# Norm scratch in two halves of 256 tokens, and token input staged in eight transfers, in an eight-core decoder trunk

## Chip, cores and metric

The kernel runs on the 8 cores of one Trainium2 chip, one launch, the same program on every core. The metric is the device time of the slowest core in microseconds (us). The work is split by batch: each core takes one prompt of 2048 tokens and 16 sample tokens, so the cores don't exchange data.

## What is computed

A trunk of four layers over hidden size 1024. Each layer normalises, mixes, adds, normalises again, attends into 256 memory tokens, adds. The two mixers are long; what the change touches is the norm ahead of each mixer and each attention (8 norms in all) and the loading of `x_prompt`.

```python
def rms_norm(x, g):
    xf = x.astype(jnp.float32)
    y = xf * lax.rsqrt(jnp.mean(xf * xf, axis=-1, keepdims=True) + EPS)
    return (y * g.astype(jnp.float32)).astype(x.dtype)

for i in range(DEPTH):                      # DEPTH = 4
    hp = rms_norm(xp, norm_mix_g[i]); hs = rms_norm(xs, norm_mix_g[i])
    ...                                     # even i: pooling + spatial gating; odd i: short convolution
    xp = xp + op; xs = xs + os_
    kp, vp = memory_kv(mem_prompt, norm_mem_g[i], w_k[i], w_v[i])
    xp = xp + cross_attend(rms_norm(xp, norm_xattn_g[i]), kp, vp, w_q[i], w_o[i])
    xs = xs + cross_attend(rms_norm(xs, norm_xattn_g[i]), cache_mem_k[i], cache_mem_v[i], w_q[i], w_o[i])
y_prompt = rms_norm(xp, norm_final_g)
```

## The kernel before, in words

Activations lie transposed, features on the partitions: `XP` (fp32, 8 chunks of 128 features by 2064 tokens) holds the residual, `H` (bf16) the normed input of a stage. Tokens are cut into five blocks `BLK`: four of 512 and one of 16 (the samples). A weight of 128 columns is multiplied with a block as 8 matmuls of 128x512 that add up in one of the eight PSUM banks (`PSA`); `proj` does this for the five blocks in turn and takes its bank from `next_acc`, which goes round all eight.

**Order.** A small recorder (`Prog`) appends each operation to the list of its engine in the order in which the Python code stands, and adds semaphore waits from keys: a reader waits for the last writer of a key, a writer for its last writer and its readers. Nothing is reordered: what stands later in the code stands later on its engine. `P.group("pe", ...)` is one such entry of several matmuls. All instructions are issued at L169 of the profile (the replay loop), so rows are told apart by tile names, and not by lines.

**The norm** (`rms_norm_fm`). For each block: ScalarE (ACT) squares all 8 chunks into the bf16 scratch `TB` in one instruction; TensorE (PE) multiplies them with a matrix of ones, 8 matmuls into bank 4, so that each partition holds the sum; ACT turns that into `RS` = exp(-0.5 ln(mean + eps)) in two instructions; VectorE (DVE) writes `H` = `XP` * gain * `RS`, 8 instructions. One scratch serves all blocks: the square writes the keys `TBALL` (all of `TB`), the logarithm writes `RS`, and bank 4 is the only bank.

**Around a norm.** On PE the five groups of a norm stand behind the last output projection (`out_proj`, whose results DVE adds to `XP`) and ahead of all projections that read `H`. After a norm in front of an even layer's mixer the first PE work is `e1_a(0)`, which writes banks 4 and 5; after the others it is a `proj`, whose bank is that of `next_acc`.

**The input.** `x_prompt` comes in four transfers of 2 MB (512 tokens each) from the SP queue into `xstage`, which is `TT` rows 0 and 1 together (keys `TK[0]`, `TK[1]`). After each, PE transposes 32 pieces of 128x128 in fp32, and DVE and ACT in turn copy 8 results of 128x512 into `XP`. The next transfer is issued when PE has read the whole of `xstage`. Behind them on the SP queue stand the samples (`OST`) and the memory tokens (`TT` row 2), and behind the transposes on PE the keys and values of layer 0.

Of the kernel before, what the change touches and what calls it, by code (L numbers as in the profile page):

```python
# [171 lines left out]
def build_program():  # L172
# [29 lines left out]
    with ExitStack() as st:  # L202
# [112 lines left out]
        def proj(wv, wkey, col0, nk, src, srckey, evac, blks=range(5)):  # L315
            for bi in blks:
# [7 lines left out]
                P.group("pe", fns, reads=[wkey] + [(srckey, kc, bi) for kc in range(nk)], writes=psk(b))  # L324
                evac(bi, b, n)

        def rms_norm_fm(gbase, dst, dstkey, fp32_out=False):
            for bi in range(5):
                t0, n = BLK[bi]
                P.op("act", I("activation", out=TBf[:, 0:8 * n].rearrange("p (k n) -> p k n", k=8),  # L330
                                                               in_=XP[:, :, t0:t0 + n], func=AF.Square),
                     reads=[("XP", kc, bi) for kc in range(8)], writes=[TBALL])
                fns = [I("matmul", PSA[:, 4, 0:n], lhsT=onesb[:], rhs=TBf[:, kc * n:(kc + 1) * n],
                                                     start=(kc == 0), stop=(kc == 7)) for kc in range(8)]
                P.group("pe", fns, reads=[TBALL, "onesb"], writes=psk(4))
                P.op("act", I("activation", out=RS[:, 0:n], in_=PSA[:, 4, 0:n], func=AF.Ln,
                                                        bias=EPSC[:, 0:1], scale=1.0 / D),
                     reads=psk(4) + ["EPSC"], writes=["RS"])
                P.op("act", I("activation", out=RS[:, 0:n], in_=RS[:, 0:n], func=AF.Exp, scale=-0.5),
                     reads=["RS"], writes=["RS"])  # L340
                for kc in range(8):
                    P.op("dve", I("scalar_tensor_tensor", 
                        out=dst(kc, t0, n), in0=XP[:, kc, t0:t0 + n], scalar=gcol(gbase + kc),
                        in1=RS[:, 0:n], op0=ALU.mult, op1=ALU.mult),
                        reads=[("XP", kc, bi), "RS", "GV"], writes=[(dstkey, kc, bi)])

        EPSC = sb("EPSC", [128, 1], F32)
        P.op("pool", I("memset", EPSC[:], EPS), writes=["EPSC"])
# [15 lines left out]
                    fc = pr * 2 + jj  # L364
                    proj(wv, wkey, jj * 128, 8, src, srckey, resid_add(fc))

        xstage = TT[:, 0:2, :].rearrange("p a b -> p (a b)")[:, 0:4096].rearrange("p (a b) -> p a b", a=4)
        for q4 in range(4):
            P.dma("sp", I("dma_start", 
                out=xstage, in_=xp_d[q4 * 512:(q4 + 1) * 512, :].rearrange("(t p) f -> p t f", p=128)),  # L370
                writes=[TK[0], TK[1]])
            for kc in range(8):
                b = next_acc()
                fns = [I("transpose", out=PSA[:, b, t * 128:(t + 1) * 128],
                                                              in_=xstage[:, t, kc * 128:(kc + 1) * 128],
                                                              identity=ident[:]) for t in range(4)]
                P.group("pe", fns, reads=[TK[0], TK[1], "ident"], writes=psk(b))
                eng = "act" if kc % 2 else "dve"
                if eng == "act":
                    P.op("act", I("activation", out=XP[:, kc, q4 * 512:(q4 + 1) * 512],  # L380
                                                                         in_=PSA[:, b, :], func=AF.Copy),
                         reads=psk(b), writes=[("XP", kc, q4)])
                else:
                    P.op("dve", I("tensor_copy", out=XP[:, kc, q4 * 512:(q4 + 1) * 512],
                                                                          in_=PSA[:, b, :]),
                         reads=psk(b), writes=[("XP", kc, q4)])
        P.dma("sp", I("dma_start", out=OST[0:16, :], in_=xs_d), writes=["OST"])
        b = next_acc()
        P.group("pe", [I("transpose", out=PSA[:, b, kc * 16:(kc + 1) * 16],
# [376 lines left out]
        def attention(i):  # L766
# [37 lines left out]
            for bi in range(4):  # L804
                t0 = BLK[bi][0]
                for h in range(4):
                    s = n_it
                    par = s % 2
                    n_it += 1
                    ksb, vsb = kvb[par][0], kvb[par][1]  # L810
                    P.dma("pool", I("dma_start", out=ksb, in_=ck_d[i, s].rearrange("(a p) c -> p a c", p=128)),
                          writes=[TK[par][0]])
                    P.dma("pool", I("dma_start", out=vsb, in_=cv_d[i, s].rearrange("(a p) c -> p a c", p=128)),
                          writes=[TK[par][1]])
                    for mt in range(2):
                        P.group("pe", [I("matmul", PSA[:, mt, :], lhsT=KT[:, 2 * h + dcc, mt * 128:(mt + 1) * 128],
                                         rhs=YA[:, 2 * h + dcc, t0:t0 + 512], start=(dcc == 0), stop=(dcc == 1))
                                       for dcc in range(2)],
                                reads=["KT", ("YA", 2 * h, bi), ("YA", 2 * h + 1, bi)], writes=psk(mt))
                    for hf in range(2):  # L820
                        P.op("pe", I("matmul", PSA[:, 2 + hf, :], lhsT=SEL[:, s, :], rhs=QS[:, hf * 512:(hf + 1) * 512],
                                     start=True, stop=True), reads=["SEL", "OST"], writes=psk(2 + hf))
                    if s > 0:
                        sample_pv(s - 1)
                    P.op("act", I("activation", out=ex, in_=PSA[:, 0:2, :], func=AF.Exp), reads=psk(0, 1), writes=[EXK])
                    for hf in range(2):
                        for mt in range(2):
                            for hh in range(2):
                                hd = hf * 2 + hh
                                P.op("dve", I("scalar_tensor_tensor", out=TB[:, 0, 0:256],  # L830
                                              in0=ksb[:, mt, hd * 256:(hd + 1) * 256], scalar=1.0,
                                              in1=PSA[:, 2 + hf, hh * 256:hh * 256 + 256], op0=ALU.mult, op1=ALU.mult,
                                              accum_out=SC[:, s, mt, hd:hd + 1]),
                                     reads=[TK[par][0]] + psk(2 + hf), writes=[("TB", 0, 0), ("SC", s)])
                    P.group("pe", [I("matmul", PSA[:, 4, :], lhsT=onesb[:], rhs=ex[:, mt, :],
                                     start=(mt == 0), stop=(mt == 1)) for mt in range(2)],
                            reads=[EXK, "onesb"], writes=psk(4))
                    for dcc in range(2):
                        P.group("pe", [I("matmul", PSA[:, 6 + dcc, :], lhsT=VM[:, mt, (2 * h + dcc) * 128:(2 * h + dcc + 1) * 128],
                                         rhs=ex[:, mt, :], start=(mt == 0), stop=(mt == 1)) for mt in range(2)],  # L840
                                reads=[EXK, "VM"], writes=psk(6 + dcc))
                    P.op("act", I("activation", out=RS[:], in_=PSA[:, 4, :], func=AF.Ln), reads=psk(4), writes=["RS"])
                    P.op("act", I("activation", out=RS[:], in_=RS[:], func=AF.Exp, scale=-1.0), reads=["RS"], writes=["RS"])
                    for dcc in range(2):
                        P.op("dve", I("tensor_tensor", out=YA[:, 2 * h + dcc, t0:t0 + 512],
                                                                           in0=PSA[:, 6 + dcc, :], in1=RS[:], op=ALU.mult),
                             reads=psk(6 + dcc) + ["RS"], writes=[("YA", 2 * h + dcc, bi)])
# [36 lines left out]
        for bi in range(5):  # L884
# [5 lines left out]
                                                          start=(kc == 0), stop=(kc == 7)) for kc in range(8)],  # L890
                    reads=[TBALL, "onesb"], writes=psk(4))
            P.op("act", I("activation", out=RS[:, 0:n], in_=PSA[:, 4, 0:n], func=AF.Ln,
                                                    bias=EPSC[:, 0:1], scale=1.0 / D), reads=psk(4) + ["EPSC"], writes=["RS"])
            P.op("act", I("activation", out=RS[:, 0:n], in_=RS[:, 0:n], func=AF.Exp, scale=-0.5), reads=["RS"], writes=["RS"])
            for kc in range(8):
                P.op("dve", I("scalar_tensor_tensor", 
                    out=yst[:, kc, 0:n], in0=XP[:, kc, t0:t0 + n], scalar=gcol(112 + kc), in1=RS[:, 0:n],
                    op0=ALU.mult, op1=ALU.mult), reads=[("XP", kc, bi), "RS", "GV"], writes=[TK[0], TK[1]])
# [62 lines left out]
```

How the kernel before makes its waits and increments, by code:

```python
            def body(eng):  # L150
                for waits, fn, sig in self.ops[e]:
                    for k, v in waits:
                        eng.wait_ge(semh[k], v)
                    if fn is None:
                        continue
                    ins = fn(eng)
                    if sig is not None:
                        if sig[0] == "eng":
                            ins.then_inc(semh[sig[1]], 1)
                        else:
                            ins.then_inc(semh[sig], 16)
```

## Time and profile before

| | |
|---|---|
| median of the 2 timed runs | 3662.1 us (3658.24 to 3665.96) |
| the profiled execution: time | 3648.88 us |
| its span, slowest core | 3647.4 us (cores 3631.6 to 3647.4) |
| PE busy | 3125.6 us, 86% of the span, 17289 matmuls |
| DVE busy | 1671.0 us, 46% |
| ACT busy | 901.6 us, 25% |
| granted TensorE clock, mean of the core | 0.907 (1 is 2.4 GHz, 0.5 is 1.2 GHz) |

The span runs from the first to the last instruction of the slowest core. A busy share is a mean over stages that have different limits, so a stage has to be looked at by its own rows: the timeline gives start, duration, engine, operation and, in brackets, how long the engine had stood idle and what ended that.

### The profile page before, as it was taken

To read this page: it belongs to the slowest core of one execution; us is meant where nothing else is said; L and a number is where in the kernel's file an instruction comes from. 1 tells how busy PE (TensorE), PEld (TensorE's weight loads), DVE (VectorE), ACT (ScalarE), POOL (GpSimd) and SP (SyncE) were. 2 spreads that over 40 slices of the span, in tenths; PEclk is the share of its full clock that TensorE was granted. 3 is DMA by queue.
4 is the path that set the end of the run, shared out by engine and by line. 5 is a ranking of instruction groups with operands and counts; after the bars stand their busy time and mean duration, and the time that the engine had idled before them with its cause. 6 is when DMAs were issued, how large, how long until landed. Compare 5 with 4: busy or idle time off the path is not lost.

```text
span 3647.4 us, 49519 instructions; the slowest of 8 cores (3631.6 to 3647.4 us)
## 1 busy us (share of the span) xinstructions
PE 3125.6 (86%) x17289; PEld 1553.2 (43%) x17592; DVE 1671.0 (46%) x3338; ACT 901.6 (25%) x1476; POOL 276.7 (8%) x349
## 2 busy tenths in 40 slices
PE   3489998788799999978869999888779999997883
PEld 2364444334344444433437444333434444443333
DVE  1263365263445444435445346526344444542653
ACT  1331030432222022133223102133132202214312
POOL 0000000011000000001100000002100000000100
PEclk7689999878899999987879999987889999998796
DMA  4503233186322323326751222319713232231832
GB/s 129 105 13 47 31 38 50 29 127 100 56 35 36 42 29 47 41 43 106 100 109 25 38 34 34 54 23 147 101 35 43 28 47 35 35 43 29 133 53 93
DMA packets 258105, 213.71 MB, mean 59 GB/s; under 512 B 6708, under 2 KB 216908, under 8 KB 257706
## 3 DMA queue, kind: packets, MB, share of 16 engines
q0 software_dynamic: 244992, 173.04, 34.8%
q1 hardware_dynamic: 12874, 37.50, 3.1%
q8 instruction: 149, 2.44, 0.3%
q14 instruction: 90, 0.74, 0.1%
HBM read 366.00 MB, written 19.62 MB: 106 GB/s over the span
## 4 chain that ended last, share of the span: by engine, by line
PE 80%; DVE 7%; ACT 5%; DMA 4%; issue 4%; DVEq 0%; another core or an unknown queue 0%; SPq 0%; ACTq 0%; POOL 0%; POOLq 0%
PE PSA L169 80%; DVE TB L169 3%; DVE TT L169 3%; ACT TB L169 3%; ACT RS L169 1%; DMA TT<-xp 1%; DVE H L169 1%; DMA WB<-w_o 1%; ACT TT L169 1%; DMA TT<-ck 0%; ACT L169 0%; DMA WB<-w_v 0%; DMA yp<-TT 0%; DMA TT<-spool 0%; DVE YA L169 0%
## 5 line engine op out<-in xcount | busy, mean ns | idle before, releaser
L169 PE MATMUL PSA<-H,WB 128*128 128x512 bf16 (+1 forms) x8530 | 1590.7, 343 | 20.0 <-DVE YA L169 6.9
L169 PEld LDWEIGHTS PSA<-H,WB 128*128 128x128 bf16 x8704 | 741.6, 98 | 863.7 <-issue 28.2
L169 PE MATMUL PSA<-YA,WB 128*128 128x512 bf16 (+1 forms) x3753 | 683.8, 338 | 18.8 <-DVE VST L169 8.2
L169 PEld LDWEIGHTS PSA<-YA,WB 128*128 128x128 bf16 x3840 | 322.2, 98 | 380.9 <-issue 21.1
L169 DVE TENSOR_TENSOR XP<-PSA,XP 128x512 f32<-128x512 f32 (+1 forms) x480 | 272.9, 586 | 398.7 <-PE PSA L169 398.7
L169 ACT ACTIVATE TT<-PSA 128x512 f32<-128x512 f32 (+3 forms) x339 | 190.0, 560 | 880.9 <-PE PSA L169 769.4
L169 DVE SCALAR_TENSOR_TENSOR TB<-TT,PSA 128x256 bf16<-128x256 bf16 x512 | 215.6, 421 | 315.0 <-PE PSA L169 260.1
L169 DVE TENSOR_TENSOR TT<-PSA,TT 128x512 f32<-128x512 f32 (+1 forms) x320 | 188.3, 588 | 364.7 <-PE PSA L169 331.5
L169 PE MATMUL PSA<-TB,onesb 128*128 128x512 bf16 (+1 forms) x452 | 166.7, 512 | 191.9 <-ACT TB L169 175.4
L169 ACT ACTIVATE YA<-PSA 128x512 bf16<-128x512 f32 (+1 forms) x368 | 192.0, 543 | 452.4 <-PE PSA L169 450.1
L169 DVE SCALAR_TENSOR_TENSOR H<-XP,GV,RS 128x512 bf16<-128x512 f32 (+1 forms) x320 | 182.6, 643 | 126.7 <-ACT RS L169 126.7
L169 ACT ACTIVATE TB<-XP 128x4096 bf16<-128x4096 f32 (+1 forms) x45 | 132.4, 2943 | 369.0 <-DVE XP L169 369.0
L169 DVE SCALAR_TENSOR_TENSOR TT<-TT,GV 128x2048 f32<-128x2048 f32 (+1 forms) x96 | 158.0, 1646 | 83.8 <-ACT TT L169 76.7
L169 PE MATMUL PSA<-ident,TT 128*128 128x128 f32 (+3 forms) x402 | 74.8, 358 | 132.0 <-DVE TT L169 43.3
L169 ACT ACTIVATE TB<-PSA 128x512 bf16<-128x512 f32 (+2 forms) x144 | 104.6, 740 | 245.2 <-PE PSA L169 245.2
L169 PEld LDWEIGHTS PSA<-TB,onesb 128*128 128x128 bf16 x488 | 47.0, 120 | 266.0 <-issue 262.6
L169 PE MATMUL PSA<-ES,TT 128*128 128x1 bf16 x1024 | 97.4, 164 | 68.2 <-ACT ES L169 1.1
L169 PE MATMUL PSA<-WB,H 128*128 128x256 bf16 (+1 forms) x1216 | 145.3, 278 | 10.7 <-ACT RS L169 10.7
L169 PEld LDWEIGHTS PSA<-WB,H 128*128 128x128 bf16 (+1 forms) x1216 | 116.9, 98 | 34.2 <-issue 17.6
L169 PEld LDWEIGHTS PSA<-ident,TT 128*128 128x128 f32 (+3 forms) x402 | 66.5, 192 | 140.1 <-issue 139.4
L169 POOL DMA_DIRECT2D WB<-w_in_c x64 | 56.0, 874 | 899.9 <-PE PSA L169 899.9
L169 DVE TENSOR_TENSOR TT<-TT 128x2048 f32<-128x2048 f32 x40 | 91.7, 2293 | 68.4 <-ACT TT L169 65.9
(103 smaller groups left out, 1820.4 us busy)
## 6 DMA issues: line engine op xcount, KB each, us to landing
TT<-ck POOLq DMA_DIRECT2D x64, 512.0 KB, 7.9
TT<-cv POOLq DMA_DIRECT2D x64, 512.0 KB, 6.8
WB<-w_in_c POOLq DMA_DIRECT2D x64, 512.0 KB, 5.9
WB<-w_in_ab POOLq DMA_DIRECT2D x40, 512.0 KB, 5.7
WB<-w_k POOLq DMA_DIRECT2D x16, 512.0 KB, 12.2
TT<-xp SPq DMA_DIRECT2D x4, 2048.0 KB, 8.6
WB<-w_v POOLq DMA_DIRECT2D x16, 512.0 KB, 10.1
WB<-w_out_ab POOLq DMA_DIRECT2D x16, 512.0 KB, 5.3
```

Of the source, the lines that this page charges most:

```text
L169: return lambda e: getattr(e, method)(*args, **kw)
```

## The change

In `rms_norm_fm` each block of 512 tokens is taken as two slices of 256, nine slices per norm with the 16 samples. A counter `nrm["k"]` runs through all norms, and its parity `p` chooses one half of `TB` (keys `SQK[p]`), one half of `RS` (`RSK[p]`) and bank 4 or 5. The order of the operations in a slice is that of a block before. The counter advances by nine per norm, so the four mixer norms begin and end with `p = 0` and the four attention norms with `p = 1`. Where `RS` is used elsewhere (attention core, final norm) the key becomes both halves; nothing else changes there. The input comes in eight transfers of 1 MB that go in turn to `TT` row 0 and row 1, each with its own key; each is followed by 16 transposes and 8 copies of 128x256.

```diff
         def rms_norm_fm(gbase, dst, dstkey, fp32_out=False):
             for bi in range(5):
-                t0, n = BLK[bi]
-                P.op("act", I("activation", out=TBf[:, 0:8 * n].rearrange("p (k n) -> p k n", k=8),
-                                                               in_=XP[:, :, t0:t0 + n], func=AF.Square),
-                     reads=[("XP", kc, bi) for kc in range(8)], writes=[TBALL])
-                fns = [I("matmul", PSA[:, 4, 0:n], lhsT=onesb[:], rhs=TBf[:, kc * n:(kc + 1) * n],
-                                                     start=(kc == 0), stop=(kc == 7)) for kc in range(8)]
-                P.group("pe", fns, reads=[TBALL, "onesb"], writes=psk(4))
...
+                t0b, nb = BLK[bi]
+                for t0 in range(t0b, t0b + nb, 256):
+                    n = min(256, t0b + nb - t0)
+                    p = nrm["k"] % 2
+                    nrm["k"] += 1
+                    sq = TBf[:, p * 2048:p * 2048 + 8 * n].rearrange("p (k n) -> p k n", k=8)
+                    rs = RS[:, p * 256:p * 256 + n]
+                    P.op("act", I("activation", out=sq, in_=XP[:, :, t0:t0 + n], func=AF.Square),
+                         reads=[("XP", kc, bi) for kc in range(8)], writes=[SQK[p]])
+                    P.group("pe", [I("matmul", PSA[:, 4 + p, 0:n], lhsT=onesb[:], rhs=sq[:, kc, :],
+                                     start=(kc == 0), stop=(kc == 7)) for kc in range(8)],
+                            reads=[SQK[p], "onesb"], writes=psk(4 + p))
+                    P.op("act", I("activation", out=rs, in_=PSA[:, 4 + p, 0:n], func=AF.Ln, bias=EPSC[:, 0:1], scale=1.0 / D),
+                         reads=psk(4 + p) + ["EPSC"], writes=[RSK[p]])
+                    P.op("act", I("activation", out=rs, in_=rs, func=AF.Exp, scale=-0.5), reads=[RSK[p]], writes=[RSK[p]])
+                    for kc in range(8):
+                        P.op("dve", I("scalar_tensor_tensor", out=dst(kc, t0, n), in0=XP[:, kc, t0:t0 + n],
+                                      scalar=gcol(gbase + kc), in1=rs, op0=ALU.mult, op1=ALU.mult),
+                             reads=[("XP", kc, bi), RSK[p], "GV"], writes=[(dstkey, kc, bi)])
...
-        for q4 in range(4):
-            P.dma("sp", I("dma_start", 
-                out=xstage, in_=xp_d[q4 * 512:(q4 + 1) * 512, :].rearrange("(t p) f -> p t f", p=128)),
-                writes=[TK[0], TK[1]])
+        for q8 in range(8):
+            xst = TT[:, q8 % 2, 0:2048].rearrange("p (a b) -> p a b", a=2)
+            xk = TK[q8 % 2]
+            P.dma("sp", I("dma_start", out=xst, in_=xp_d[q8 * 256:(q8 + 1) * 256, :].rearrange("(t p) f -> p t f", p=128)),
+                  writes=[xk])
             for kc in range(8):
                 b = next_acc()
...
+                P.group("pe", [I("transpose", out=PSA[:, b, t * 128:(t + 1) * 128], in_=xst[:, t, kc * 128:(kc + 1) * 128],
+                                 identity=ident[:]) for t in range(2)], reads=[xk, "ident"], writes=psk(b))
```

How the instructions of the first norm stand on ACT, before (`TB<-XP` is the square, `RS<-PSA,EPSC` the logarithm, `RS<-RS` the exponential; in brackets the semaphores an instruction waits for):

```order
L169 ACTIVATE TB<-XP 128x4096 [waits s_dve]
L169 ACTIVATE RS<-PSA,EPSC 128x512 [waits s_pe]
L169 ACTIVATE RS<-RS 128x512 [waits s_act]
L169 ACTIVATE TB<-XP 128x4096
L169 ACTIVATE RS<-PSA,EPSC 128x512 [waits s_act,s_dve,s_pe]
L169 ACTIVATE RS<-RS 128x512 [waits s_act]
L169 ACTIVATE TB<-XP 128x4096
```

Each square stood behind the logarithm and exponential of the block ahead of it. The same place on ACT with the change:

```order
L169 ACTIVATE TB<-XP 128x2048 [waits s_dve]
L169 ACTIVATE RS<-PSA,EPSC 128x256 [waits s_pe]
L169 ACTIVATE RS<-RS 128x256 [waits s_act]
L169 ACTIVATE TB<-XP 128x2048
L169 ACTIVATE RS<-PSA,EPSC 128x256 [waits s_pe]
L169 ACTIVATE RS<-RS 128x256 [waits s_act]
L169 ACTIVATE TB<-XP 128x2048
L169 ACTIVATE RS<-PSA,EPSC 128x256 [waits s_dve,s_pe]
```

The triple of square, logarithm and exponential comes eight times instead of four, at half the width, in the same sequence; the first wait for DVE moves from the second logarithm to the third.

The SP queue at the start of the program, before, from the last of the small loads to the memory tokens:

```order
L169 DMA TT<-conv_w 96x128 [waits s_dma4]
L169 DMA TT<-xp 128x4x1024 [waits s_dma5,s_pe]
L169 DMA TT<-xp 128x4x1024 [waits s_dma6,s_pe]
L169 DMA TT<-xp 128x4x1024 [waits s_dma7,s_pe]
L169 DMA TT<-xp 128x4x1024 [waits s_dma8,s_pe]
L169 DMA OST<-xs 16x1024
L169 DMA TT<-mem 128x2x1024
```

Every transfer waited for PE. The same place on SP with the change:

```order
L169 DMA TT<-conv_w 96x128 [waits s_dma4]
L169 DMA TT<-xp 128x2x1024 [waits s_dma5,s_pe]
L169 DMA TT<-xp 128x2x1024
L169 DMA TT<-xp 128x2x1024 [waits s_dma6,s_pe]
L169 DMA TT<-xp 128x2x1024 [waits s_dma7,s_pe]
L169 DMA TT<-xp 128x2x1024 [waits s_dma8,s_pe]
L169 DMA TT<-xp 128x2x1024 [waits s_dma9,s_pe]
L169 DMA TT<-xp 128x2x1024 [waits s_dma10,s_pe]
L169 DMA TT<-xp 128x2x1024 [waits s_dma11,s_pe]
L169 DMA OST<-xs 16x1024
L169 DMA TT<-mem 128x2x1024
```

The second transfer waits for nothing but its turn, and each later one for the transposes of the slice two ahead of it.

## Rows read from the trace of the kernel before

**Rows 1.** The page, its part 4: shares of the chain that ended last.

```profile
PE 80%; DVE 7%; ACT 5%; DMA 4%; issue 4%; DVEq 0%; another core or an unknown queue 0%; SPq 0%; ACTq 0%; POOL 0%; POOLq 0%
```

**Rows 2.** Who waited for whom: us in total, times, longest us.

```profile
PE PSA L169 <- ACT TB L169: 175.4, 40, 6.7
...
ACT RS L169 <- DVE H L169: 43.5, 8, 5.4
...
PE PSA L169 <- DMA TT<-xp: 35.5, 4, 9.8
```

**Rows 3.** Timeline, layer 0's attention norm: start us, us, engine, instruction, idle before and releaser.

```profile
656.19 0.69 ACT L169 ACTIVATE RS<-PSA,EPSC 128x512 f32<-128x512 f32 x1 [3.81 <-PE PSA L169]
...
657.50 3.60 ACT L169 ACTIVATE TB<-XP 128x4096 bf16<-128x4096 f32 x1
...
661.25 3.57 PE L169 MATMUL PSA<-TB,onesb 128*128 128x512 bf16 x8 [5.16 <-ACT TB L169]
...
664.92 0.69 ACT L169 ACTIVATE RS<-PSA,EPSC 128x512 f32<-128x512 f32 x1 [3.81 <-PE PSA L169]
...
674.96 0.29 ACT L169 ACTIVATE TB<-XP 128x128 bf16<-128x128 f32 x1
675.15 5.39 DVE L169 SCALAR_TENSOR_TENSOR H<-XP,GV,RS 128x512 bf16<-128x512 f32 x8 [3.33 <-ACT RS L169]
...
675.84 14.06 PE L169 MATMUL PSA<-H,WB 128*128 128x512 bf16 x62
680.69 0.27 ACT L169 ACTIVATE RS<-PSA,EPSC 128x16 f32<-128x16 f32 x1 [5.44 <-DVE H L169]
...
681.18 1.55 ACT L169 ACTIVATE YA<-PSA 128x512 bf16<-128x512 f32 x3
```

**Rows 4.** Timeline, end of layer 0's mixer norm (an even layer).

```profile
193.39 0.27 ACT L169 ACTIVATE RS<-PSA,EPSC 128x16 f32<-128x16 f32 x1 [5.44 <-DVE H L169]
...
193.81 9.93 PE L169 MATMUL PSA<-WB,H 128*128 128x256 bf16 x64 [5.37 <-ACT RS L169]
194.08 1.26 DVE L169 SCALAR_TENSOR_TENSOR H<-XP,GV,RS 128x16 bf16<-128x16 f32 x8 [0.83 <-ACT RS L169]
```

**Rows 5.** Timeline, first group of layer 1's mixer norm.

```profile
954.58 3.21 PE L169 MATMUL PSA<-TB,onesb 128*128 128x512 bf16 x8 [0.54 <-DVE SCX L169]
```

**Rows 6.** Timeline, input staging and the work behind it.

```profile
23.37 44.86 SPq L169 DMA_DIRECT2D TT<-xp  x4
...
33.06 6.63 PE L169 MATMUL PSA<-ident,TT 128*128 128x128 f32 x32 [9.79 <-DMA TT<-xp]
...
47.60 6.20 PE L169 MATMUL PSA<-ident,TT 128*128 128x128 f32 x32 [7.91 <-DMA TT<-xp]
...
77.51 6.59 PE L169 MATMUL PSA<-ident,TT 128*128 128x128 f32 x32 [9.73 <-DMA TT<-xp]
...
91.49 0.48 DVE L169 TENSOR_SCALAR TB<-PSA,GV 128x256 bf16<-128x256 f32 x1 [0.18 <-DVE TB L169]
```

**Rows 7.** DMA issues: KB each, median us from issue to landing.

```profile
TT<-xp SPq DMA_DIRECT2D x4, 2048.0 KB, 8.6
...
yp<-TT SPq DMA_DIRECT2D x16, 512.0 KB, 2.6
TT<-mem SPq DMA_DIRECT2D x4, 1024.0 KB, 7.0
```

**Rows 8.** Timeline, matmuls of 128x256 with a weight load each, at either clock.

```profile
887.51 3.57 PE L169 MATMUL PSA<-WB,TB 128*128 128x256 bf16 x16 [4.16 <-DVE TB L169]
...
893.39 1.91 PE L169 MATMUL PSA<-WB,TB 128*128 128x256 bf16 x16
```

**Rows 9.** Windows, engine PE: stretch, its us, PE busy (count), granted clock, DMA share, GB/s.

```profile
657.50:666.20 8.70, 3.57 (x8) 0.50 0.50 95
749.00:849.00 100.00, 80.28 (x398) 0.76 0.98 152
```

**Rows 10.** Windows, PE: 12 us from the restart after a norm, dearest and cheapest of eight.

```profile
193.80:205.80 12.00, 10.56 (x74) 0.76 0.01 1
675.80:687.80 12.00, 11.76 (x54) 1.00 0.00 0
```

**Rows 11.** By line and form: count, busy us, mean ns, idle before (weight loads of the norm).

```profile
L169 PEld LDWEIGHTS PSA<-TB,onesb 128*128 128x128 bf16 x488 | 47.0, 120 | 266.0 <-issue 262.6
```

More of the change, by code:

```diff
@@ L325, in proj @@
                 evac(bi, b, n)
+        SQK = [[("TB", 0, b_) for b_ in range(4)], [("TB", 0, 4)] + [("TB", 1, b_) for b_ in range(4)]]
+        RSK = [("RS", 0), ("RS", 1)]
+        nrm = {"k": 0}
         def rms_norm_fm(gbase, dst, dstkey, fp32_out=False):
             for bi in range(5):
-                t0, n = BLK[bi]
-                P.op("act", I("activation", out=TBf[:, 0:8 * n].rearrange("p (k n) -> p k n", k=8),
-                                                               in_=XP[:, :, t0:t0 + n], func=AF.Square),
-                     reads=[("XP", kc, bi) for kc in range(8)], writes=[TBALL])
@@ L333, in rms_norm_fm @@
-                fns = [I("matmul", PSA[:, 4, 0:n], lhsT=onesb[:], rhs=TBf[:, kc * n:(kc + 1) * n],
-                                                     start=(kc == 0), stop=(kc == 7)) for kc in range(8)]
-                P.group("pe", fns, reads=[TBALL, "onesb"], writes=psk(4))
-                P.op("act", I("activation", out=RS[:, 0:n], in_=PSA[:, 4, 0:n], func=AF.Ln,
-                                                        bias=EPSC[:, 0:1], scale=1.0 / D),
-                     reads=psk(4) + ["EPSC"], writes=["RS"])
@@ L339, in rms_norm_fm @@
[L339 to L345, printed above, removed]
+                t0b, nb = BLK[bi]
@@ L365, in out_proj @@
                     proj(wv, wkey, jj * 128, 8, src, srckey, resid_add(fc))
-        xstage = TT[:, 0:2, :].rearrange("p a b -> p (a b)")[:, 0:4096].rearrange("p (a b) -> p a b", a=4)
-        for q4 in range(4):
-            P.dma("sp", I("dma_start",
-                out=xstage, in_=xp_d[q4 * 512:(q4 + 1) * 512, :].rearrange("(t p) f -> p t f", p=128)),
-                writes=[TK[0], TK[1]])
+        for q8 in range(8):
[3 more added lines that the diff above has]
+                  writes=[xk])
@@ L372, in build_program @@
             for kc in range(8):
                 b = next_acc()
[L374 to L382, printed above, removed]
-                else:
-                    P.op("dve", I("tensor_copy", out=XP[:, kc, q4 * 512:(q4 + 1) * 512],
-                                                                          in_=PSA[:, b, :]),
-                         reads=psk(b), writes=[("XP", kc, q4)])
+                P.group("pe", [I("transpose", out=PSA[:, b, t * 128:(t + 1) * 128], in_=xst[:, t, kc * 128:(kc + 1) * 128],
+                                 identity=ident[:]) for t in range(2)], reads=[xk, "ident"], writes=psk(b))
@@ L387, in build_program @@
+                if kc % 2:
+                    P.op("act", I("activation", out=XP[:, kc, q8 * 256:(q8 + 1) * 256], in_=PSA[:, b, 0:256], func=AF.Copy),
+                         reads=psk(b), writes=[("XP", kc, q8 // 2)])
+                else:
+                    P.op("dve", I("tensor_copy", out=XP[:, kc, q8 * 256:(q8 + 1) * 256], in_=PSA[:, b, 0:256]),
+                         reads=psk(b), writes=[("XP", kc, q8 // 2)])
         P.dma("sp", I("dma_start", out=OST[0:16, :], in_=xs_d), writes=["OST"])
@@ L841, in attention @@
                                 reads=[EXK, "VM"], writes=psk(6 + dcc))
-                    P.op("act", I("activation", out=RS[:], in_=PSA[:, 4, :], func=AF.Ln), reads=psk(4), writes=["RS"])
-                    P.op("act", I("activation", out=RS[:], in_=RS[:], func=AF.Exp, scale=-1.0), reads=["RS"], writes=["RS"])
+                    P.op("act", I("activation", out=RS[:], in_=PSA[:, 4, :], func=AF.Ln), reads=psk(4), writes=[RSK])
+                    P.op("act", I("activation", out=RS[:], in_=RS[:], func=AF.Exp, scale=-1.0), reads=[RSK], writes=[RSK])
                     for dcc in range(2):
@@ L846, in attention @@
                                                                            in0=PSA[:, 6 + dcc, :], in1=RS[:], op=ALU.mult),
-                             reads=psk(6 + dcc) + ["RS"], writes=[("YA", 2 * h + dcc, bi)])
+                             reads=psk(6 + dcc) + [RSK], writes=[("YA", 2 * h + dcc, bi)])
                     P.op("act", I("activation", out=ES[:, s], in_=SC[:, s], func=AF.Exp),
@@ L892, in build_program @@
             P.op("act", I("activation", out=RS[:, 0:n], in_=PSA[:, 4, 0:n], func=AF.Ln,
-                                                    bias=EPSC[:, 0:1], scale=1.0 / D), reads=psk(4) + ["EPSC"], writes=["RS"])
-            P.op("act", I("activation", out=RS[:, 0:n], in_=RS[:, 0:n], func=AF.Exp, scale=-0.5), reads=["RS"], writes=["RS"])
+                                                    bias=EPSC[:, 0:1], scale=1.0 / D), reads=psk(4) + ["EPSC"], writes=[RSK])
+            P.op("act", I("activation", out=RS[:, 0:n], in_=RS[:, 0:n], func=AF.Exp, scale=-0.5), reads=[RSK], writes=[RSK])
             for kc in range(8):
@@ L897, in build_program @@
                     out=yst[:, kc, 0:n], in0=XP[:, kc, t0:t0 + n], scalar=gcol(112 + kc), in1=RS[:, 0:n],
-                    op0=ALU.mult, op1=ALU.mult), reads=[("XP", kc, bi), "RS", "GV"], writes=[TK[0], TK[1]])
+                    op0=ALU.mult, op1=ALU.mult), reads=[("XP", kc, bi), RSK, "GV"], writes=[TK[0], TK[1]])
             ntile = 4 if bi < 4 else 1
```

## The prediction

> **What bounds the kernel now.** I read the page first. The chain that ended last is 80% PE [rows 1], so a change is worth what it does to the stretches in which PE stands idle. The waits say which of these it can reach: PE waits 175.4 us in 40 pieces for the squares of the norms and 35.5 us in 4 pieces for the token input [rows 2]. Third, the timeline of one norm. Its steady step from one logarithm to the next is 664.92 - 656.19 = 8.73 us [rows 3], and in it nothing overlaps on the way round: ACT squares (3.60), PE starts its group 0.15 later (3.57, with 5.16 idle before it), ACT has waited 3.81 for that when it takes the logarithm, then comes the exponential, then the next square. DVE writes `H` beside the next round, 8 instructions in 5.39, and is not waited for, with one exception: the 16-token logarithm waits 5.44 until DVE has let go of `RS` [rows 3]. After an attention norm this delays only ACT: PE has begun the next projection at 675.84. After an even layer's mixer norm it delays PE too, by 5.37, because `e1_a(0)` writes bank 4, which that logarithm must read first [rows 4]. Fourth, the staging: transfer and transposes follow each other strictly, 7.9 to 9.8 us of waiting and about 6.2 to 6.6 us of transposes, four times, until 77.51 + 6.59 = 84.1 [rows 6].
>
> **The norm: two halves don't overlap.** The new keys let the next slice's square write while PE still reads this one's. But the square stands on ACT behind the logarithm of the slice before, and that logarithm waits for PE: the order on ACT is unchanged. What remains is twice the number of steps at half the width. That ACT keeps to its order is visible: three copies of finished projections run back to back, without a gap, from 681.18, though PE had begun those projections at 675.84; they stood behind the waiting logarithm [rows 3]. The Trainium skill (TensorE: Matmul & The Clock Gate, section on the array's architecture, at its note on queue depths) says that ACT and DVE are strict first-in-first-out, which speaks against this change; by that rule the step would be the sum below, without it the ACT-bound step of the third rival, and the trace agrees with the rule.
>
> Step of a slice. ACT takes (3.60 - 0.29) / (4096 - 128) = 0.834 ns per element beyond its fixed part [rows 3], so the square of 2048 is 3.60 - 1.71 = 1.89, and logarithm and exponential lose 0.21 each (logarithm 0.69 to 0.48). For PE the nearest row is 16 matmuls of 128x256 with a weight load each at the low clock, 3.57, so 1.79 for 8, which is 1.78 less than a block's group [rows 8, 3]. The step is 8.73 - 1.71 - 1.78 - 0.21 - 0.21 = 4.82, against 4.36 for half a block. Were PE at the full clock, 8 would take 0.96 [rows 8] and the step 3.99; I take the low clock, at which every steady group of rows 3 ran (3.57 for 8 of 512, granted clock 0.50 in that step [rows 9]), because PE's share of the step gets smaller (1.79 of 4.82, before 3.57 of 8.73).
>
> One norm. First to last full-width logarithm: 7 x 4.82 = 33.7, before 3 x 8.73 = 26.2, so **+7.5**. Only half a block's square is now hidden behind the preceding projections, which is in this count. The first group on PE is half as long: it saves 1.6 at the low clock (3.21 [rows 5]) and 0.9 at the full one (14.06/62 = 0.227 each [rows 3]); I take 1.3. The last logarithm and exponential save 0.4. Net **+5.8** per norm, +46.4 for eight.
>
> DVE's 64 half-wide writes cost more in total but stay hidden: a wide one costs 5.39/8 = 0.67, a 16-wide one 1.26/8 = 0.16 [rows 3, 4], so a 256-wide one about 0.41, 8 of them 3.3, below the step of 4.82. Without that cover it would not matter much: PE's first projection needs only block 0 of `H`.
>
> Ends of the norms. The last logarithm finds its half of `RS` free, since the slice two ahead is done. In layers 0 and 2 PE's 5.37 shrinks to that short logarithm and its handover, about 0.5: 2 x -4.9 = **-9.8**. In layers 1 and 3 the attention norm now ends on bank 5, and counting the calls of `next_acc`, the next projection starts there: about +0.5 each, **+1.0**. Nothing else is queued behind that logarithm that PE wants.
>
> Restart. After a norm PE comes back at either level of its clock. Over 12 us the dearest restart cost 12 x (1 - 0.76) = 2.9 us and the cheapest nothing [rows 10]; the cheap one had a 3.57 us group shortly before it. Half as long a group should leave PE at 1.2 GHz more often. Between 0 and +12 for eight norms; I take **+4**.
>
> **The staging.** The first two transfers go out together, so the second lands about when the 2 MB did, 23.37 + 9.5 = 32.9 [rows 6]. From there one buffer's round is landing plus 16 transposes (half of 6.2 to 6.6, so 3.2), and there are three more rounds. A 1 MB landing isn't in this stretch: 512 KB out take 2.6, 2 MB in 8.6 and 1 MB of memory tokens 7.0, issued behind other work [rows 7]. A line between the first two gives 4.6; I take 5.0. End: 32.9 + 3 x (5.0 + 3.2) + 3.2 = 60.7, so 23.4 earlier. With 7.0 it is 66.7 (-17). If landing vanished, PE would still need eight times 3.2 from about 30, 55.6 (-28). The copies are 256 wide and stay under PE: a DVE instruction of that width takes 0.48 with 0.18 before it [rows 6], four per slice 2.6 against 3.2. The memory tokens stand right behind on SP and land some 7 after the last issue near 53, about when the last transposes end; what follows waits for PE and moves along. **-23.**
>
> **Sum.** -23 + 46.4 - 9.8 + 1.0 + 4 = +18.6. The profiled execution took 3648.9 and would take 3667; the median of the runs shown is 13 above it, so on that base 3662.1 + 18.6 = **3681**.
>
> **Rivals.**
> First, the clock stays up in the norm. PE's idle piece in a step falls from 5.16 to about 3.0, so it is never away as long. Then each of 56 steps is 0.83 shorter, -46, and the restarts cost no extra, -4: 3631. The Trainium skill (TensorE: Matmul & The Clock Gate, section on loop structure) says that PE stays warm when matmuls follow closely and goes cold over a long wait, which is this rival's rule. Against it: in the attention core PE is busy 80 of 100 us, in far shorter pieces, and still the granted clock is 0.76 [rows 9]; a PE busy for less than half of each step should not do better.
>
> Second, slower by over 2%: weight loads show. Each half-wide matmul needs its own load of the ones, 120 ns mean [rows 11]. If these no longer hide behind 256 columns, 8 x 0.12 is +0.96 per slice, x 64 = +61: 3742. It decides from about 0.11 per load, where the sum passes +73. Against it: 16 such pairs at the low clock take 3.57, which is 0.223 each with everything in it [rows 8].
>
> Third, the halves do overlap. Then ACT sets the step: 1.89 + 0.48 and an exponential of about that, 2.9 instead of 4.82, x 56 = -107: 3574. The order on ACT excludes it, unless PE's groups turn out not to be awaited.
>
> Fourth, the staging gains nothing, because the memory tokens or the weights behind it become what PE waits for: 3704.
>
> **How the numbers follow.** Forecast 0.83, clock 0.07, weight loads 0.04, overlap 0.02, no staging gain 0.04. The forecast's own range: step +-0.15 (56 of them: 8), staging -28 to -17, restart 0 to +12, runs of the kernel before from 3649 to 3666: 3655 to 3705. Reaching a little towards the first and fourth rival, 3645 to 3712 holds 8 in 10. About 2%, 73 us, is what a measurement of this kernel can tell from no change. Faster by more: the overlap, 0.02. Slower: weight loads, 0.04. Within 2%: 0.94.
>
> **What would show it.** In the norms: steps of 4.8 between logarithms, squares of 1.9, ACT idle about 2.0 before each logarithm for PE, granted clock near 0.5 to 0.6; the waits for squares in 64 and more pieces; no 5.4 wait for DVE, and PE's 5.37 ahead of `e1_a(0)` down to 0.5. In the staging: transposes over near 61. Steps near 4.0 would mean the clock; steps near 5.8 the loads; steps near 2.9 overlap. The prediction is wrong if transposes end before 55 or after 68, or if PE finds something else to wait for behind either place.

## The result, and the profile after

The changed kernel takes 3689.7 us (median of its runs, lowest 3682.7); the kernel before takes 3658.0 in the runs beside it. The ratio is **1.0082, 95% interval 1.0069 to 1.0094**, so about 30 us slower (0.0082 x 3658), inside the range and within 2%. The profiled execution has a span of 3688.9 us on its slowest core, before 3647.4; the mean of the eight cores' spans rose by 34 us. (The profiles of `half_only`, `stg8` and `banks` caught one die at a lower granted clock, so their rows are of cores of the other die, and `banks` has a single time that can be compared and no interval.)

The page of the changed kernel, lines of its head and of its parts 1 and 4 (engine busy us, share, count; shares of the chain that ended last):

```profile
span 3688.9 us, 50892 instructions; the slowest of 8 cores (3666.4 to 3688.9 us)
...
PE 3150.3 (85%) x17549; PEld 1587.4 (43%) x17848; DVE 1710.1 (46%) x3610; ACT 923.2 (25%) x1588; POOL 276.7 (7%) x349
...
PE 79%; DVE 6%; ACT 6%; DMA 5%; issue 4%; DVEq 0%; ACTq 0%; SPq 0%; POOLq 0%
```

Nothing moved by more than a point [rows 1]. The waits of the same execution (who waited for whom: us in total, times, longest) say where to look:

```profile
ACT RS L169 <- PE PSA L169: 279.7, 117, 3.8
...
PE PSA L169 <- ACT TB L169: 217.5, 72, 7.2
...
PE PSA L169 <- DMA TT<-xp: 21.3, 6, 7.4
```

PE's waiting for `TB` grew from 175.4 us in 40 pieces to 217.5 in 72. Of the 72, 64 (191.8 us) are eight in each of the eight norms; 4 belong to the final norm and 4 to the sums of the attention core, which the change leaves alone. Before, 32 of the 40 (150.2 us) were the eight norms', so the 175.4 that the prediction starts from holds 25 us that this change could not reach. Waiting for the token input fell from 35.5 to 21.3. ACT's eight waits of 5.4 for `RS` to come free [rows 2] are gone.

Timeline of the changed kernel, core 4, attention norm of layer 0 (start us, us, engine, instruction, idle before and releaser), which answers to [rows 3]:

```profile
639.89 0.47 ACT L169 ACTIVATE RS<-PSA,EPSC 128x256 f32<-128x256 f32 x1 [2.11 <-PE PSA L169]
640.45 0.42 ACT L169 ACTIVATE RS<-RS 128x256 f32<-128x256 f32 x1
640.77 1.89 ACT L169 ACTIVATE TB<-XP 128x2048 bf16<-128x2048 f32 x1
640.97 3.25 DVE L169 SCALAR_TENSOR_TENSOR H<-XP,GV,RS 128x256 bf16<-128x256 f32 x8 [1.63 <-ACT RS L169]
...
642.81 1.86 PE L169 MATMUL PSA<-TB,onesb 128*128 128x256 bf16 x8 [3.02 <-ACT TB L169]
644.77 0.47 ACT L169 ACTIVATE RS<-PSA,EPSC 128x256 f32<-128x256 f32 x1 [2.11 <-PE PSA L169]
...
671.27 0.27 ACT L169 ACTIVATE RS<-PSA,EPSC 128x16 f32<-128x16 f32 x1 [0.60 <-PE PSA L169]
671.44 15.72 PE L169 MATMUL PSA<-H,WB 128*128 128x512 bf16 x62 [0.27 <-DVE H L169]
```

The round is what it was, at half the width: square, PE's group, logarithm, exponential, next square. The step is 644.77 - 639.89 = 4.88 for 256 tokens, before 8.73 for 512. ACT still waits 2.11 for PE and PE 3.02 for ACT. The last logarithm of the norm now waits 0.60 for PE, where it waited 5.44 for DVE. After an even layer's mixer norm that is what PE gains, shown here for layer 0 [rows 4]:

```profile
179.46 0.27 ACT L169 ACTIVATE RS<-PSA,EPSC 128x16 f32<-128x16 f32 x1 [0.61 <-PE PSA L169]
...
179.87 2.50 PE L169 MATMUL PSA<-WB,H 128*128 128x256 bf16 x11 [0.52 <-ACT RS L169]
```

PE's wait ahead of `e1_a(0)` fell from 5.37 to 0.52. Windows on PE, core 4 (stretch, its us, PE busy and count, granted clock, DMA share, GB/s): one step of the norm, and 12 us from the restart after the attention and the mixer norm of layer 0 [rows 9, 10].

```profile
640.00:644.90 4.90, 1.86 (x8) 0.50 1.09 191
...
671.00:683.00 12.00, 11.73 (x52) 0.82 0.01 1
...
179.80:191.80 12.00, 10.49 (x81) 0.83 0.00 1
```

The clock in the norm stayed at its lower level, 1.2 GHz. The restarts cost 12 x 0.18 = 2.2 and 12 x 0.17 = 2.0 us; before, on core 2, they cost nothing and 2.9 [rows 10].

The staging, timeline of PE on core 4 [rows 6], and the landing times of the page's DMA part (KB each, median us from issue to landing) [rows 7]:

```profile
29.09 5.92 PE L169 MATMUL PSA<-ident,TT 128*128 128x128 f32 x32 [7.38 <-DMA TT<-xp]
37.91 3.65 PE L169 MATMUL PSA<-ident,TT 128*128 128x128 f32 x16 [2.90 <-DMA TT<-xp]
...
53.15 2.69 PE L169 MATMUL PSA<-ident,TT 128*128 128x128 f32 x16 [4.24 <-DMA TT<-xp]
...
64.11 3.65 PE L169 MATMUL PSA<-ident,TT 128*128 128x128 f32 x16 [5.40 <-DMA TT<-xp]
...
TT<-xp SPq DMA_DIRECT2D x8, 1024.0 KB, 7.0
```

Transposes and transfers overlap, and the last transposes end at 67.8 on this core; in the mean of the cores 64.5, before 80.1. PE still waits for most of the transfers. In the median a transfer took 7.0 us to land on this core (4.8 to 9.2), and 6.6 over the 64 of all cores; twice the bytes took 8.6 on the core shown before and 8.4 over the 32 of all cores.

### The profile page after: what moved, and what is told of

The parts are those of the page before. It is cut to its first block, busy times and chain, and to the rows that moved or that the text cites. A ratio compares the mean times of both kernels' runs of the same rounds, so it can differ in the third digit from the quotient of the medians.

```text
span 3688.9 us, 50892 instructions; the slowest of 8 cores (3666.4 to 3688.9 us)
## 1 busy us (share of the span) xinstructions
PE 3150.3 (85%) x17549; PEld 1587.4 (43%) x17848; DVE 1710.1 (46%) x3610; ACT 923.2 (25%) x1588; POOL 276.7 (7%) x349
## 4 chain that ended last, share of the span: by engine, by line
PE 79%; DVE 6%; ACT 6%; DMA 5%; issue 4%; DVEq 0%; ACTq 0%; SPq 0%; POOLq 0%
PE PSA L169 79%; ACT TB L169 3%; DVE TB L169 3%; DVE TT L169 2%; ACT RS L169 1%; DMA TT<-ck 1%; DMA TT<-xp 1%; DMA WB<-w_o 1%; DMA WB<-w_v 1%; ACT TT L169 1%; ACT L169 0%; DVE YA L169 0%; DMA TT<-spool 0%; DMA yp<-TT 0%; DVEq L153 0%
## 5 line engine op out<-in xcount | busy, mean ns | idle before, releaser
L169 PE MATMUL PSA<-TB,onesb 128*128 128x256 bf16 (+2 forms) x714 | 180.6, 409 | 234.8 <-ACT TB L169 217.5
L169 DVE SCALAR_TENSOR_TENSOR H<-XP,GV,RS 128x256 bf16<-128x256 f32 (+1 forms) x576 | 217.8, 451 | 120.0 <-ACT RS L169 117.7
L169 ACT ACTIVATE TB<-XP 128x2048 bf16<-128x2048 f32 (+2 forms) x77 | 138.4, 1797 | 368.4 <-DVE XP L169 368.4
L169 PEld LDWEIGHTS PSA<-TB,onesb 128*128 128x128 bf16 x744 | 79.3, 126 | 287.9 <-issue 262.7
L169 PEld LDWEIGHTS PSA<-ES,TT 128*128 128x128 bf16 x1024 | 65.3, 97 | 126.0 <-issue 126.0
## 6 DMA issues: line engine op xcount, KB each, us to landing
WB<-w_k POOLq DMA_DIRECT2D x16, 512.0 KB, 11.8
```

Of the source, the lines that this page charges most:

```text
L169: return lambda e: getattr(e, method)(*args, **kw)
```

## The experiments

Two theories stood against each other. The forecast's: the recorder's order on ACT decides, so the second half of the scratch does nothing for the steps, and halving the slices costs the fixed parts and handovers twice. The rival: the halves do help, and something else (the width, the clock, the loads) hides it. Each kernel below is the changed kernel or the one before with one edit, or such a kernel with one edit more; the last three are built on each other. The edits are shortened: `...` stands for what is left out.

### The staging alone, and the norm alone

`stg_only` is the kernel before with the eight 1 MB transfers; `nrm_only` is the changed kernel with the old four of 2 MB.

```diff
  stg_only, on the kernel before:
-        for q4 in range(4):
-            P.dma("sp", I("dma_start", out=xstage, ...), writes=[TK[0], TK[1]])
+        for q8 in range(8):
+            P.dma("sp", I("dma_start", out=xst, ...), writes=[TK[q8 % 2]])
  nrm_only, on the changed kernel: the same lines the other way round
```

> The kernel before with the new staging alone (eight transfers of 1 MB, rows 0 and 1 of TT in turn); the norm is that of before. Additive theory: the two parts don't touch each other, and the staging is worth what the traces of before and after show for it, the last input transposes ending 15.6 us earlier in the mean of the cores: 3658 - 16 = 3642 us, ratio 0.996. Rival (the gain is taken back by what stands behind, memory tokens and weights): 3658 us, ratio 1.000.

> The kernel after with the old staging (four transfers of 2 MB): the norm's change alone. Additive theory: 56 steps at 4.89 instead of 24 at 8.67 give +66, the first groups -10, the ends of the norms -12, restarts a few: +46 to +48, 3705 us, ratio 1.013. Rival (part of the loss comes from the two parts together, or from restarts of PE): below 3695 us.

Measured: `stg_only` 0.9953 (0.992 to 0.9986), about -17 us; its last transposes end at 64.8 in the mean of the cores, and its norms have steps of 8.73. `nrm_only` 1.0114 (1.009 to 1.0138), about +42 us, with the steps of the changed kernel. The two parts sum to +25, the whole change gave +30, which the intervals allow. There is no sign that the parts act on each other: a gain at the start of the program and a larger loss in the norms.

### The second half of the scratch taken away

`half_only` keeps the slices of 256 but uses one half of `RS`, one bank, and one key for all of `TB`.

```diff
-                    p = nrm["k"] % 2
+                    p = 0
...
-                         reads=[("XP", kc, bi) for kc in range(8)], writes=[SQK[p]])
+                         reads=[("XP", kc, bi) for kc in range(8)], writes=[TBALL])
```

> The kernel after with slices of 256 but without the second buffers: one half of TB under the key of the whole, one half of RS, bank 4 alone. Order theory (ACT's order, not the buffers, decides): the step stays at 4.89 us and only the last logarithm again waits for VectorE, about 3.3 us, which PE sees in layers 0 and 2: 3690 + 5 = 3695 us. Rival (the second halves do buy overlap, which the halving used up): the step grows to 6 us or more, 3750 us and up.

Measured 1.0089 (1.0057 to 1.0122), the same as with both halves. Timeline of ACT, core 4, attention norm of layer 0:

```profile
647.15 0.47 ACT L169 ACTIVATE RS<-PSA,EPSC 128x256 f32<-128x256 f32 x1 [2.11 <-PE PSA L169]
...
648.04 1.89 ACT L169 ACTIVATE TB<-XP 128x2048 bf16<-128x2048 f32 x1
...
652.04 0.47 ACT L169 ACTIVATE RS<-PSA,EPSC 128x256 f32<-128x256 f32 x1 [2.11 <-PE PSA L169]
```

The step is 4.89 and ACT's wait 2.11; the changed kernel has 4.88 and 2.11. In the steady step the second buffers are worth nothing. At a norm's end they are worth something: without them the last logarithm waits for DVE again, and after the mixer norms of layers 0 and 2 PE waits 3.2 and 3.6 us for it instead of 0.5. That is about 6 us in all, too little for the interval to show.

### The second buffers without the halving

`buf512` gives blocks of 512 two places for the square (`TB`, and the part of `H` that the norm writes later), two of `RS` and two banks. The order of the operations is the old one, the staging the new one.

```diff
+                p = nrm["k"] % 2
+                if p == 0:
+                    sq = TBf[:, 0:8 * n].rearrange("p (k n) -> p k n", k=8); sk = TBALL
+                else:
+                    sq = H[:, :, t0:t0 + n]; sk = [("H", kc, bi) for kc in range(8)]
+                rs = (RS, RS2)[p][:, 0:n]
                 P.op("act", I("activation", out=sq, in_=XP[:, :, t0:t0 + n], func=AF.Square), ..., writes=[sk])
                 P.group("pe", [I("matmul", PSA[:, 4 + p, 0:n], lhsT=onesb[:], rhs=sq[:, kc, :], ...
```

> The kernel after with blocks of 512 again but with the second buffers: the square goes in turn to TB and to the block of H that is written later, RS has a second buffer of 512, banks 4 and 5 in turn; same order of operations, new staging. Order theory: the step stays at 8.7 us, what is left of the second buffers is that the last logarithm no longer waits 5.4 us, which PE sees in layers 0 and 2: 3642 - 10 = 3632 us. Rival (buffers alone overlap): steps of 5 to 6 us, 24 steps shorter by about 3: 3560 us.

Measured 0.9916 (0.9884 to 0.9949). Timeline of ACT, core 0, attention norm of layer 0:

```profile
634.94 0.69 ACT L169 ACTIVATE RS<-PSA,EPSC 128x512 f32<-128x512 f32 x1 [3.81 <-PE PSA L169]
...
636.25 3.60 ACT L169 ACTIVATE H<-XP 128x4096 bf16<-128x4096 f32 x1
...
643.67 0.69 ACT L169 ACTIVATE RS<-PSA,EPSC 128x512 f32<-128x512 f32 x1 [3.81 <-PE PSA L169]
...
654.53 0.27 ACT L169 ACTIVATE RS<-PSA,EPSC 128x16 f32<-128x16 f32 x1 [0.59 <-PE PSA L169]
```

The squares go to different places in turn, and the step is still 8.73 with 3.81 of waiting, as in [rows 3]. Only the norm's last logarithm gains (0.59, before 5.44). Between this kernel and the changed one lie the halving and the place of the second buffers: 1.0082 - 0.9916 = 1.7%, about 61 us. As the place changes nothing in the steady step, the halving is the loss. That the buffers give a little at a norm's end is shown by the rows alone: the interval overlaps that of `stg_only`, the same staging without them.

### The order changed: the square issued ahead

`ahead256` is the changed kernel with one thing moved: the square of slice i+2 stands on ACT right behind the exponential of slice i, and squares 0 and 1 stand first. `ahead512` does the same to `buf512`.

```diff
+            square(0)
+            square(1)
+            for i, (bi, t0, n, p) in enumerate(sl):
-                    P.op("act", I("activation", out=sq, in_=XP[:, :, t0:t0 + n], func=AF.Square), ...)
                     P.group("pe", [...], reads=[SQK[p], "onesb"], writes=psk(4 + p))
                     P.op("act", I("activation", out=rs, ..., func=AF.Ln, ...))
                     P.op("act", I("activation", out=rs, in_=rs, func=AF.Exp, scale=-0.5), ...)
+                square(i + 2)
```

> The kernel after with one thing moved: ACT's list has the square of the next slice ahead of the logarithm of this one (squares 0 and 1, then per slice logarithm, exponential, square two slices on); slices of 256, halves of TB and RS, banks 4 and 5 and the staging as in after. Order theory: PE's group of the next slice runs while ACT does logarithm, exponential and square, so the step falls from 4.89 to ACT's own 2.8 or VectorE's 3.3 (8 writes of 0.41), and PE's restart comes some 15 us earlier per norm than in after: 3690 - 8 x 15 = 3570 us, ratio 0.976, between 3550 and 3600. Rival (PE, PSUM or TB hold the step, order is not what was missing): no more than 1% below after, 3655 us and up.

> Blocks of 512 with second buffers (square in turn into TB and into the block of H that is written later, RS and a second RS, banks 4 and 5) and the square of the next block ahead of the logarithm of this one; new staging. Order theory: ACT needs 4.9 us per block and VectorE 5.4, PE's own groups 3.6; PE restarts about 14 us after the first logarithm instead of 28, and then has to follow VectorE for two blocks, an effective gain of about 12 per norm, more in layers 0 and 2: 3632 - 100 = 3535 us, ratio 0.967, between 3515 and 3565. Against the same blocks and buffers in the old order it differs by the order alone. Rival (buffers are enough, order adds nothing): the 3627 us of that kernel.

Measured: `ahead256` 0.9778 (0.9764 to 0.9792), 111 us below the changed kernel; `ahead512` 0.9707 (0.9694 to 0.9721), 76 us below `buf512`. Timeline of ACT, core 5 of `ahead256`, attention norm of layer 0:

```profile
625.19 0.46 ACT L169 ACTIVATE RS<-PSA,EPSC 128x256 f32<-128x256 f32 x1
...
626.06 1.89 ACT L169 ACTIVATE TB<-XP 128x2048 bf16<-128x2048 f32 x1
627.86 0.46 ACT L169 ACTIVATE RS<-PSA,EPSC 128x256 f32<-128x256 f32 x1
...
636.49 0.47 ACT L169 ACTIVATE RS<-PSA,EPSC 128x256 f32<-128x256 f32 x1 [0.38 <-DVE H L169]
...
639.66 0.47 ACT L169 ACTIVATE RS<-PSA,EPSC 128x256 f32<-128x256 f32 x1 [0.39 <-DVE H L169]
```

ACT has no idle time at first and the step is 2.67, its three instructions back to back (2.77, of which 0.1 overlaps); later it is 3.17, and the releaser is DVE's write of `H`: 8 instructions that took 3.25 in the changed kernel. DVE sets the step once ACT no longer waits for PE; in the kernel before, only a norm's last logarithm had waited for it. Timeline of ACT, core 3 of `ahead512`, the same norm:

```profile
625.12 0.67 ACT L169 ACTIVATE RS<-PSA,EPSC 128x512 f32<-128x512 f32 x1
...
629.92 0.67 ACT L169 ACTIVATE RS<-PSA,EPSC 128x512 f32<-128x512 f32 x1
...
638.02 0.27 ACT L169 ACTIVATE RS<-PSA,EPSC 128x16 f32<-128x16 f32 x1 [3.89 <-DVE H L169]
```

A block of 512 takes 4.80, which is less than two slices of 2.67. With the order put right the halving still costs 0.9778 - 0.9707 = 0.7%, about 26 us. In the old order the second halves gave nothing to the step (`half_only`); the new order on the same keys, buffers and banks gave 3% with slices of 256 and 2% with blocks of 512. So the order on ACT is what was missing, and not the buffers' number or size. The new order with a single buffer was not run; what second buffers are worth under it is therefore not shown.

### More places for the input

`stg8` is the changed kernel with eight places for the eight transfers (in `H` and `YA`, which are dead at that time), so no transfer waits for transposes. The edit does one thing more: in the changed kernel the first transfer shares a key with the small loads ahead of it, here it doesn't, and it is issued at 15.3 us instead of 21.8 (core 4 of each).

```diff
+        XST = [V[:].rearrange("p a b -> p (a b)").bitcast(F32)[:, k * 2048:(k + 1) * 2048]... for V in (H, YA) for k in range(4)]
-            xst = TT[:, q8 % 2, 0:2048].rearrange("p (a b) -> p a b", a=2)
-            xk = TK[q8 % 2]
+            xst = XST[q8]
+            xk = ("XST", q8)
```

> The kernel after, but the eight 1 MB transfers go to eight places (H and YA, which nothing uses yet), so that none waits for transposes. Landing theory (the staging of after is bound by issue-to-landing of about 6.5 us after every reuse of a row): transfers land one after the other, about 2.7 us apart, PE's transposes of 2.3 to 3.6 per slice become the bound and end near 52 instead of 64.5: 3690 - 13 = 3677 us, ratio 1.0052. Rival (bytes per us or PE bind the staging already): 3690 us, ratio 1.0085.

Measured 1.0064 (1.0041 to 1.0086), which can't be told from the changed kernel by the times; the last transposes end at 53.9 in the mean of the cores instead of 64.5. Of these 10.6 us the earlier issue accounts for 3.3, by which the first transfer lands earlier (25.8 instead of 29.1), and the places for the other 7.3. Timeline of PE, core 4:

```profile
34.22 3.46 PE L169 MATMUL PSA<-ident,H 128*128 128x128 f32 x16 [1.98 <-DMA H<-xp]
...
52.07 1.94 PE L169 MATMUL PSA<-ident,YA 128*128 128x128 f32 x16 [2.21 <-DMA YA<-xp]
```

PE still waits before these groups of sixteen transposes: the transfers land 3.7 us apart in the mean of the cores. I had expected 2.7. What sets the 3.7 wasn't taken apart.

### A version that beats both

`ahead512_stg8` joins the two. `banks` also gives the norm's two banks numbers that the first work after it writes last (6 and 7 ahead of `e1_a`, otherwise three and four behind `next_acc`). `banks_early` also gives the six small loads ahead of the input keys of their own, so that the first input transfer doesn't stand behind their waits.

```diff
  banks, on ahead512_stg8:
+            e1 = gbase in (0, 16)
+            bk = (6, 7) if e1 else ((acc["b"] - 3) % 8, (acc["b"] - 4) % 8)
-                P.group("pe", [I("matmul", PSA[:, 4 + p, 0:n], ...
+                P.group("pe", [I("matmul", PSA[:, bk[p], 0:n], ...
  banks_early, on banks, six loads like this one:
-                out=T0[r0:r0 + 32, 0:128], in_=src.rearrange(...)), writes=[TK[0]])
+                out=T0[r0:r0 + 32, 0:128], in_=src.rearrange(...)), writes=[("GVL", GL())])
```

> Blocks of 512 with second buffers and the square one block ahead, and the input in eight places: a version meant to beat both kernels. If the parts add up: 3535 - 13 = 3522 us, ratio 0.963. Rival (the work behind the staging, the memory tokens above all, takes the staging's part back): 3535 us.

> The version with blocks of 512, second buffers, the square one block ahead and the input in eight places, with one thing changed: the norm's two banks are no longer 4 and 5 but such that the first work behind the norm doesn't want them (6 and 7 ahead of e1_a(0), elsewhere two that next_acc reaches four groups later). Bank theory (in layers 0 and 2, and after the attention norms of layers 1 and 3, PE waits until the 16-token logarithm has read bank 4 or 5, and that logarithm waits for VectorE): PE restarts 12 to 14 us after the first logarithm also there, instead of 18; worth 6 twice ahead of e1_a, and about 2 twice ahead of a projection, which then follows VectorE: 3541 - 16 = 3525 us, ratio 0.964. Rival (PE then waits for VectorE's H instead): 3541 us, ratio 0.968.

> As the kernel with other banks, and the six small loads ahead of the token input get a key each instead of sharing the key of TT row 0, so that they no longer wait for one another and the input's first transfer is issued near 4 us instead of 22. Theory (the head of the program is bound by that chain of loads): the last input transposes end some 15 to 20 us earlier, 3508 us, ratio 0.959. Rival (the weights of layer 0, which the POOL queue loads until about 23 us, or the landing of memory tokens and weights behind, take it back): 3525 us.

Measured: `ahead512_stg8` 0.9684 (0.9665 to 0.9702). `banks` has one time, 3528.3, and no ratio; its cores 0 to 3 have spans of 3513 to 3525 where the same cores of `ahead512_stg8` have 3528 to 3539, about 14 less (16 expected). `banks_early` **0.9624 (0.9604 to 0.9644)**, 3522 us, the fastest of all and 4.5% below the changed kernel. The places took 8 us off `ahead512` (13 expected), and the early loads 14 off the spans of cores 0 to 3 of `banks`, though 6 off its one time (17 expected). The rows say where each stopped. Timeline of `banks`, core 0, around the end of layer 0's mixer norm:

```profile
139.75 16.49 DVE L169 SCALAR_TENSOR_TENSOR H<-XP,GV,RS 128x512 bf16<-128x512 f32 x31
...
145.43 7.15 PE L169 MATMUL PSA<-WB,H 128*128 128x256 bf16 x64
...
158.20 1.01 PE L169 MATMUL PSA<-WT,TB 128*128 128x128 bf16 x8 [5.63 <-DVE VST L169]
```

PE starts its 64 matmuls without waiting for a logarithm, and then waits 5.63 for DVE, which has first to finish 31 writes of `H` that stand ahead of what PE needs. Timeline of the SP queue, core 0 of `banks` and then of `banks_early`, and of PE, core 5 of `banks_early`, the staging:

```profile
15.97 2.15 SPq L169 DMA_DIRECT2D H<-xp  x4
...
3.65 2.21 SPq L169 DMA_DIRECT2D H<-xp  x4
...
10.89 3.45 PE L169 MATMUL PSA<-ident,H 128*128 128x128 f32 x16 [4.86 <-DMA H<-xp]
...
39.78 1.94 PE L169 MATMUL PSA<-ident,YA 128*128 128x128 f32 x16 [1.79 <-DMA YA<-xp]
...
49.94 3.65 PE L169 MATMUL PSA<-ident,TT 128*128 128x128 f32 x16 [7.63 <-DVE TT L169]
```

The first transfer is issued 12 us earlier than in `banks`, and the input's transposes end 12 us earlier in the mean of the cores, at 41.7 instead of 53.8. The 15 to 20 us of the expectation were counted from an issue at 22, which is the changed kernel's; the places of their own had already brought it to about 16. Then PE waits 7.63 for the memory tokens' work, and the first norm begins 10 us earlier.

## Why the prediction was right, step by step

The time came out 9 us above the forecast. The change itself was missed by a little more: +18.6 forecast, about +30 measured; the kernel before ran 4 us below the base of the sum, which hides part of it. The terms, each against the two traces (means of eight cores):

| term | predicted us | measured us |
|---|---|---|
| steps between full-width logarithms, 8 norms | +60 | +65.8 (34.2 per norm, before 26.0) |
| first group of each norm on PE | -10.4 | -10.4 |
| ends of the norms (short last logarithm, even layers, bank 5) | -12.0 | -11.8 |
| restart at the lower clock | +4 | +2.1 by the granted clock |
| not in the sum | 0 | about +4, what remains |
| staging | -23 | -15.6 |
| sum | +18.6 | +34 in the spans, +30 by the ratio |

**No overlap.** This step carried the forecast and held. The steady step has ACT's 2.11 of waiting in it, with two halves or with one (`half_only`), and falls to 2.67 when the order alone is changed (`ahead256`). The rule of the Trainium skill (TensorE: Matmul & The Clock Gate, section on the array's architecture) that ACT is strict first-in-first-out agrees with both. The third rival's price, -107 against the forecast's steps, came out as -111 in `ahead256`, where the cause it needed was supplied. That it fits so closely is luck: the rival reckoned with ACT alone, 2.9 a step, and the steps were ACT's 2.67 first and DVE's 3.17 later.

**The step's size.** Predicted 4.82; most are 4.88, a few longer. PE's group took 1.86, not 1.79; the square 1.89 as worked out; logarithm 0.47, predicted 0.48; DVE's eight writes 3.25, predicted 3.3. The mean step before was 26.0/3 = 8.67, not the 8.73 of the one I measured. Over 56 steps of one and 24 of the other these hundredths make nearly all of the 5.8 us.

**The clock.** The first rival needed a higher clock in the steps; the granted clock stayed 0.50, though PE's idle piece fell from 5.16 to 3.02. **The loads.** The second rival needed longer groups; eight matmuls with their loads took 1.86. **The norms' ends** came out as predicted: 5.37 to 0.52 ahead of `e1_a(0)`. **The restarts.** Reckoned as in the prediction, 12 us times the missing share of the clock, the eight restarts cost 15.0 us before and 17.1 after in the mean of the cores, +2.1, the forecast's way and within its 0 to +12. The cheapest and dearest of one core [rows 10] said little about the mean. The other 4 us of the spans' difference lie in the stretches between the norms and aren't explained; `nrm_only`, with the same norms, differs from the changed kernel by as much there.

**The staging** is the term that was mis-sized. Its mechanism held (transfer and transposes overlap, a round is landing plus 16 transposes), but a landing took 6.6 us in the median of all cores and not the 5.0 chosen above a line between 512 KB out and 2 MB in. A few did land in 4.8 to 5.1. The prediction had the 7.0 of the memory tokens as the other bound, with -17, and that came out: -15.6 in the trace, -17 in `stg_only`. The nearest row of the same size and direction should have weighed more than a line through two others. The fourth rival (no gain) fell.

## What to carry to other kernels

A second buffer gives overlap only if the engine that fills it is told to fill it before it waits for the first one's result: where each engine runs its list in order, read the list around the wait, and move the producer ahead of it. Without that, smaller slices only pay the fixed part of every instruction and handover more often. Once the order is right, look for the next engine in the round (here DVE) before halving anything.

## What the runs showed of the hardware that was not expected

Half of 2 MB does not land in half the time: in the median of all cores 6.6 us for 1 MB with up to two in flight on each of eight cores, 8.4 for 2 MB with one. In the changed kernel the 1 MB transfers land 4.6 us apart in the mean, in `stg8`, where none waits for transposes, 3.7, and in `banks_early` 4.1. TensorE's clock stayed at its lower level (granted 0.50) through the norm's steps although its idle pieces fell from 5.16 to 3.02 us.
